# Recurrence of the mixer: next step's products moved into the present one, products spread over four quadrants

### Which function is being tuned?

```python
def step(s, inp):
    r_t, w_t, k_t, v_t, aa_t, bb_t = inp
    sa = jnp.einsum('dbhij,dbhj->dbhi', s, aa_t)
    s = s * w_t[..., None, :] + sa[..., :, None] * bb_t[..., None, :] + v_t[..., :, None] * k_t[..., None, :]
    y_t = jnp.einsum('dbhij,dbhj->dbhi', s, r_t)
    return s, y_t
# first over 256 context tokens (only the state is kept), then over 256 latent tokens
state, ys = lax.scan(step, state0, xs)
```

### Which lines change?

For every step `front` (the sB products) is issued behind the U product of the step before, ahead of its state update; only between the context and the latent part does it follow the update. The sK products, the turned operands and the query products move into gaps of the levels. X and its transpose are no longer added together: the transpose (X0) is built up in a PSUM bank, and ScalarE copies it after every level; X1 is still added by VectorE. Products of direction 1 are written turned, so that the interleaved products of both directions use four quadrants. Waits in a level are for both directions at once. Some products for the latent half move ahead of the first step. In the expert stage a number of semaphores is reused from the first block in place of new ones; no work of it changes. The core of the diff:

```diff
+    for name, width in (("sA", 3), ("sB", 1), ("sK", 1), ("sV", 1), ("tB", 1), ("tK", 1), ("tV", 1), ("MP", 1), ("MQ", 1), ("NQ", 2),
                         ("XX", 2), ("T1", 1), ("G0", 1), ("U", 1), ("state0", 1)):
         w = width * DN * C2
...
+    def both_ways(product, signal=None, last_only=False):
+
+        for c in range(NC):
             for d in range(DIRS):
                 mm = product(d, c)
-                if signal and c == last and (d or per_direction):
+                if signal and c == NC - 1 and (d or not last_only):
                     mm.then_inc(g[signal].sem, g[signal].one())
...
+    def front(turn):
+
+        def pairs(d, c):
+            dc = d * NC + c
+            return halves(chunk(d, c), g["sB"][:, dc, :], g["sA"][:, dc, 0:C2], turned=d == 1)
 
         def first(d, c):
             dc = d * NC + c
...
+            return halves(chunk(d, c, NC * C2), g["sA"][:, dc, 0:C2], g["sB"][:, dc, :], turned=d == 1)
+
+        pe.wait_ge(g["staged"].sem, g["staged"].at(turn, 1))
+        both_ways(pairs)
+        both_ways(first, "first_done", True)
+
+    def step(turn):
...
+        def turn_x1(d, c):
+            for lo in (0, 64):
+                to = 64 - lo if d else lo
+                mm = nc.tensor.matmul(chunk(4 + d, c)[to:to + 64], g["XX"][lo:lo + 64, d, 1, c, :],
+                                      ident[lo:lo + 64, lo:lo + 64], start=c == 0, stop=False, skip_group_check=True)
+            return mm
+
+        def t1(k):
+            return lambda d, c: halves(chunk(d, c), g["cut"][:, k, d * NC + c, :], g["XX"][:, d, 1, c, :], turned=d == 1)
+
+        def d1(d, c):
+            return halves(chunk(2 + d, c), g["XX"][:, d, 0, c, :], g["T1"][:, d * NC + c, :], turned=d == 1)
+
+        def d0(k):
+            return lambda d, c: halves(chunk(4 + d, c), g["T1"][:, d * NC + c, :], g["XX"][:, d, 0, c, :],
+                                       False, k == LEVELS - 1)
 
...
+        def u(d, c):
+            return halves(chunk(4 + d, c), g["XX"][:, d, 0, c, :], g["G0"][:, d * NC + c, :], turned=d == 1)
+
+        def between(k):
+
+            if k == 0:
+                if turn:
+                    pe.wait_ge(g["summed"].sem, g["summed"].at(turn - 1, 1))
+                else:
+                    pe.wait_ge(g["lora_out"].sem, g["lora_out"].at(None, 6))
+                both_ways(keys, "pairs_done")
+            if k == 1:
+                pe.wait_ge(g["pairs_out"].sem, g["pairs_out"].at(turn, 4))
+                if lat:
+                    both_ways(more, "more_done")
+                if turn == 2:
+                    lora(1, 3, 6)
+            if k == 2:
+                if lat:
+                    pe.wait_ge(g["more_out"].sem, g["more_out"].at(i, 2))
+                if turn == 2:
+                    pe.wait_ge(g["lora_out"].sem, g["lora_out"].at(None, 8))
+                pe.wait_ge(g["state_ready"].sem, g["state_ready"].at(turn, 0))
+                both_ways(g0_state, "g0_done", True)
+            if k == 3:
+                pe.wait_ge(g["g0_done"].sem, g["g0_done"].at(turn, 1))
+                pe.wait_ge(g["tok_out"].sem, g["tok_out"].at(turn, 2))
+                both_ways(g0_keys, "g0_done")
+            if k == 4:
+                pe.wait_ge(g["g0_out"].sem, g["g0_out"].at(turn, 2))
+                if keep_state:
+                    both_ways(state_keys)
+                if lat:
+                    both_ways(out_state, "y_step", True)
+
+        for k in range(LEVELS):
+
+            if k == 0:
+                pe.wait_ge(g["x_ready"].sem, g["x_ready"].at(turn, 2))
+                both_ways(turn_x1, "x1_turned")
+            else:
+                if k > 1:
+                    pe.wait_ge(g["tok_out"].sem, g["tok_out"].at(turn, 2 * (k - 1)))
+                if k < 4:
+                    both_ways(by_token(("sV", "sB", "sK")[k - 1]))
+                pe.wait_ge(g["x_next"].sem, g["x_next"].at(turn, 2 * k))
+            pe.wait_ge(g["levels_cut"].sem, g["levels_cut"].at(turn, 2 * k + 2))
+            both_ways(t1(k), "t_done")
+            between(k)
+            pe.wait_ge(g["t_out"].sem, g["t_out"].at(turn, 2 * k + 2))
+            if k == 0:
+                pe.wait_ge(g["x0_set"].sem, g["x0_set"].at(turn, 2))
+                if lat:
+                    pe.wait_ge(g["y_kept"].sem, g["y_kept"].at(i, 0))
+                if turn == 0:
+                    pe.wait_ge(g["lora_out"].sem, g["lora_out"].at(None, 5))
+                if turn == 1:
+                    pe.wait_ge(g["kk_held"].sem, g["kk_held"].at(None, 2))
+                if turn == 2:
+                    pe.wait_ge(g["lora_out"].sem, g["lora_out"].at(None, 7))
+            else:
+                pe.wait_ge(g["x0_out"].sem, g["x0_out"].at(turn, 2 * k))
+            if k < LEVELS - 1:
+                both_ways(d1, "d_done")
+            both_ways(d0(k), "x0_done")
+
+        pe.wait_ge(g["x0_out"].sem, g["x0_out"].at(turn, 2 * LEVELS))
+        both_ways(u, "u_done")
         if turn == 0:
...
+            lora(1, 2, 2)
+        if keep_state and turn != STEPS - 1:
+            front(turn + 1)
         pe.wait_ge(g["u_out"].sem, g["u_out"].at(turn, 2))
         if keep_state:
-            both_ways(state_rates, end, "s_done", True)
+            both_ways(state_rates, "s_done")
         else:
...
+            pe.wait_ge(g["y_step"].sem, g["y_step"].at(i, 1))
+            both_ways(out_keys)
+            both_ways(out_rates, "y_step")
+        if turn == STEPS - 1:
+            front(turn + 1)
...
+    pe.wait_ge(g["p_out"].sem, g["p_out"].at(None, CTX_CHUNKS + 20))
+    pe.wait_ge(g["lora_out"].sem, g["lora_out"].at(None, 4))
+    lora(1, 0, 2)
+    lora(1, 1, 6)
+    front(0)
+    g["first_done"].n = 0
+    for turn in each_turn(g, 2 * STEPS, SCAN):
+        step(turn)
...
+        def keep_x0(k):
+            for d in range(DIRS):
+                act.wait_ge(g["x0_done"].sem, g["x0_done"].at(turn, 2 * k + d + 1))
+                nc.scalar.activation(g["XX"][:, d, 0].rearrange("p c w -> p (c w)"), flat[4 + d][:, 0:NC * C2], ACT.Copy).then_inc(
+                    g["x0_out"].sem, g["x0_out"].one())
+
         for k in range(LEVELS):
+            if k:
+                keep_x0(k - 1)
             for d in range(DIRS):
-                if (k, d) == (0, 1):
-                    take_values(1)
-                act.wait_ge(g["t_done"].sem, g["t_done"].at(turn, 2 * k + d + 1))
+                act.wait_ge(g["t_done"].sem, g["t_done"].at(turn, 2 * k + 2))
                 nc.scalar.activation(direction("T1", d), flat[d][:, 0:NC * C2], ACT.Copy).then_inc(
                     g["t_out"].sem, g["t_out"].one())
-                if not lat:
-                    aside(i, k, d)
-            if k == 1:
-                for d in range(DIRS):
+            for d in range(DIRS):
+                if 1 <= k < 4:
+                    nc.scalar.activation(direction(("tV", "tB", "tK")[k - 1], d), flat[d][:, NC * C2:2 * NC * C2],
+                                         ACT.Copy).then_inc(g["tok_out"].sem, g["tok_out"].one())
+                if k == 3:
                     act.wait_ge(g["g0_done"].sem, g["g0_done"].at(turn, d + 2))
                     nc.scalar.activation(direction("G0", d), flat[6 + d][:, 0:NC * C2], ACT.Copy).then_inc(
                         g["g0_out"].sem, g["g0_out"].one())
+                if not lat:
+                    aside(i, k, d)
+        keep_x0(LEVELS - 1)
         for d in range(DIRS):
             act.wait_ge(g["u_done"].sem, g["u_done"].at(turn, d + 1))
-            nc.scalar.activation(direction("U", d), flat[d][:, 0:NC * C2], ACT.Copy).then_inc(
+            nc.scalar.activation(direction("U", d), flat[4 + d][:, 0:NC * C2], ACT.Copy).then_inc(
                 g["u_out"].sem, g["u_out"].one())
+        if turn == 1:
+            for part in range(2):
+                take_lora(1, 2, 2, part)
         if lat:
             for d in range(DIRS):
-                act.wait_ge(g["y_step"].sem, g["y_step"].at(i, d + 1))
+                act.wait_ge(g["y_step"].sem, g["y_step"].at(i, d + 2))
                 t0 = i * C2 if d == 0 else (STEPS - 1) * C2 - i * C2
                 ins = nc.scalar.activation(g["yy"][:, d * NC:(d + 1) * NC, bass.ds(t0, C2)],
-                                           flat[4 + d][:, 0:NC * C2].rearrange("p (n w) -> p n w", n=NC), ACT.Copy)
+                                           flat[2 + d][:, 0:NC * C2].rearrange("p (n w) -> p n w", n=NC), ACT.Copy)
...
+    def start_inverse(turn):
+
+        dve.wait_ge(g["first_done"].sem, g["first_done"].at(turn, 1))
         for d in range(DIRS):
...
+            v.tensor_tensor(g["MP"][:, d * NC:(d + 1) * NC, :], flat[d][:, 0:NC * C2].rearrange("p (n w) -> p n w", n=NC),
+                            row(keep[:, d, 0:C2], NC), ALU.mult).then_inc(g["pairs_out"].sem, g["pairs_out"].one())
+        for d in range(DIRS):
+            x = g["XX"][:, d, 1]
```

(130 more changed lines are left out.)

279 lines of the change are left out of this document (61 added, 218 removed).

### What does the profiler show before the change?

One profiled execution on the slowest core, in us unless ns is written; L12 is line 12 of the kernel. 1 busy time (PEld: TensorE's weight loads), 2 busy tenths in 40 slices (PEclk: granted clock), 3 DMA queues, 4 the chain that ended last, 5 costly groups with the idle time before them and its releaser, 6 DMA issues.

```text
span 2744.5 us, 42039 instructions
## 1 busy us (share of the span) xinstructions
PE 2602.0 (95%) x18006; PEld 1724.2 (63%) x18006; DVE 960.9 (35%) x1993; ACT 563.6 (21%) x1071; POOL 148.3 (5%) x125
## 2 busy tenths in 40 slices
PE   7999999998999999999998789799999999999998
PEld 6867878887885887888877777433333333333333
DVE  1773463312377254313576653411111111111112
ACT  2100233301100223301333323111111111111112
POOL 0050000000041000000012220000000000000000
PEclk9999999999999999999999999899999999999999
DMA  6645323343554432335400002599999999999995
GB/s 228 215 167 201 114 101 123 123 154 127 183 209 160 165 111 92 123 138 194 173 14 3 4 4 93 236 426 428 428 428 428 428 428 428 428 428 428 428 428 252
DMA packets 135044, 636.06 MB, mean 232 GB/s; under 512 B 5136, under 2 KB 5408, under 8 KB 109152
## 3 DMA queue, kind: packets, MB, share of 16 engines
q1 hardware_dynamic: 133904, 629.78, 57.8%
q0 software_dynamic: 1008, 4.30, 0.4%
HBM read 633.01 MB, written 1.05 MB: 231 GB/s over the span
## 4 chain that ended last, share of the span: by engine, by line
PE 92%; DVE 4%; ACT 3%; issue 1%; DMA 1%; SPq 0%; ACTq 0%; DVEq 0%
PE bank L265 25%; PE bank L2540 17%; PE bank L2568 9%; PE bank L455 6%; PE bank L1402 5%; PE bank L477 4%; PE bank L286 4%; PE bank L1337 4%; PE bank L2502 2%; PE bank L2531 2%; PE bank L2488 2%; PE bank L1624 1%; PE bank L353 1%; PE bank L2560 1%; ACT hidT L2650 1%
## 5 line engine op out<-in xcount | busy, mean ns | idle before, releaser
L265 PE MATMUL bank<-hT,ring 128*128 128x256 f32 x3136 | 694.7, 382 | 13.0 <-DVE hT L706 13.0
L265 PEld LDWEIGHTS bank<-hT,ring 128*128 128x128 f32 x3136 | 596.3, 191 | 106.8 <-DVE hT L706 14.8
L2540 PE MATMUL bank<-ring,hsel 128*64 128x512 f32 x2112 | 462.0, 595 | 0.0
L2540 PEld LDWEIGHTS bank<-ring,hsel 128*64 128x64 f32 x2112 | 149.0, 137 | 311.5 <-issue 311.5
L2812 DVE TENSOR_SCALAR glu<-bank 128x256 f32<-128x256 f32 x66 | 28.0, 425 | 761.0 <-PE bank L2540 757.7
L2568 PE MATMUL bank<-ring,hidT 128*64 128x512 f32 x1024 | 226.8, 595 | 22.0 <-ACT hidT L2650 22.0
L1402 PE MATMUL bank<-ring 64*64 64x64 f32 (+1 forms) x5760 | 179.9, 230 | 42.1 <-DVE ring L2136 19.0
L739 DVE SCALAR_TENSOR_TENSOR a_buf<-v_pad,par,a_buf 128x256 f32<-128x256 f32 x480 | 215.8, 532 | 0.0
L1402 PEld LDWEIGHTS bank<-ring 64*64 64x64 f32 x5760 | 168.1, 141 | 54.4 <-issue 19.7
L2568 PEld LDWEIGHTS bank<-ring,hidT 128*64 128x64 f32 x1024 | 70.7, 137 | 156.0 <-issue 127.9
L2641 ACT ACTIVATE sig<-glu 128x256 f32<-128x256 f32 x66 | 27.5, 417 | 463.6 <-DVE glu L2812 463.6
(11 more groups left out here) (421 smaller groups left out, 2491.3 us busy)
## 6 DMA issues: line engine op xcount, KB each, us to landing
ring<-in_w SPq DMA_DIRECT2D x196, 2048.0 KB, 15.5
ring<-in_w_in SPq DMA_DIRECT2D x66, 2048.0 KB, 7.9
ring<-in_w_ada SPq DMA_DIRECT2D x12, 2048.0 KB, 8.1
ring<-in_w_ret_out SPq DMA_DIRECT2D x8, 2048.0 KB, 7.9
ring<-in_w_out SPq DMA_DIRECT2D x6, 2048.0 KB, 8.0
ring<-in_w_conv_out SPq DMA_DIRECT2D x4, 2048.0 KB, 8.5
ring<-in_w_attn_out SPq DMA_DIRECT2D x4, 2048.0 KB, 7.8
extra<-in_w SPq DMA_DIRECT2D x2, 2048.0 KB, 25.3
```

The lines of the kernel that those rows point to most:

```text
L265: mm = nc.tensor.matmul(out[:, j, :], w[:, k, col + j * P:col + (j + 1) * P], rhs[:, k, :], start=(k == 0), stop=(k == DC - 1))
L2540: mm = nc.tensor.matmul(half(flat[4 + b], side), g["hsel"][:, 2 * (j % 2) + k, j // 2, :], w[:, at:at + UNIT], start=False, stop=(j == 3 a ...
```

### How fast was the old version?

| what | value |
|---|---|
| time, median of 3 (lowest to highest) | 2744.94 us (2741.93 to 2745.86) |
| profiled execution, its time | 2746.3 us |
| its span | 2744.5 us |
| PE busy | 2602.0 us (95%) |
| DVE busy | 960.9 us (35%) |
| ACT busy | 563.6 us (21%) |
| POOL busy | 148.3 us (5%) |
| HBM read | 633.01 MB, 231 GB/s over the span |

### What happened to the run time?

| what | before | after |
|---|---|---|
| time, median (lowest to highest) | 2745.33 us (2741.93 to 2745.86), 4 runs | 2713.85 us (2709.6 to 2714.94), 4 runs |
| span of the profiled execution | 2744.5 us | 2711.8 us |
| first U copy of step 0 | 1450.44 | 1444.14 |
| first U copy of step 3 (last context step) | 1542.77 | 1524.29 |
| first U copy of step 7 (last latent step) | 1665.59 | 1634.06 |

The account below looks back on a forecast made before the run. The prediction took the recurrence's eight serial steps, alternating between TensorE, ScalarE and VectorE, as the bound. Latent steps 27 us plus context steps 17 minus 4 given back make 40 us less: 2705 us, between 2690 and 2722.

Parts of the forecast that it names:

- The 4.08 us for the wide pairs: Old step, between the last level's add and the next step's first add: wide pairs take 4.08 of 16.6 us.
- That nothing later hides it, and the expert stage moves as a whole: After the recurrence: the expert stage, streaming weights at 428 GB/s, keeps its length and starts earlier by the whole gain.
- The context steps, 30.8 to 26.5 us: Context steps of the recurrence: each falls from 30.8 to 26.5 us, 17 us less over four.
- The 4 us given back at the start and at the switch to latent: Products moved ahead of step 0 and the switch from context to latent cost about 4 us back.
- The latent steps, 30.8 to 24 us, 27 us over four: Latent steps of the recurrence: each falls by 6.8 us to 24 us, 27 us less over four.
- the last X0 copy, U and its copies: End of a new latent step: last X0 copy, U product and U copies take 2.3 us.
- the next first products and their masks: Between latent steps: the next step's sB products and their masks take 3.7 us.
- The five levels: Levels of a new latent step: five at 3.6 us each, 18 us.
- The price of level 0: First level of a new latent step: priced like every other level, at 3.6 us.
- The reused semaphores in the expert stage: Expert stage: reusing semaphores changes the time by zero.
- The way to a slower kernel: Every level: added X0 copies (0.38 us each) and joint waits make a step 31.5 us, kernel 2751 us; slower 0.03.

### Why was the prediction right in its sum, and where a step of it missed?

**The main cause.** The kernel became 31.5 us faster because products were moved out of the serial part of each step of the recurrence, between the copy of U and the first level's add of the next step, and because four places of the array kept the levels, which took them in, from growing by as much (the increments of X0 and the two products with the state stayed in two places). Over the four latent steps that serial part fell from 57.8 to 34.5 us while the rest grew from 65.0 to 75.3; over three context steps it fell from 36.1 to 24.7 us and the rest from 56.3 to 55.5. Either alone is not enough as far as it was tried. With every product of the recurrence in its own 64 partitions (two places of four) and nothing else changed, the new order took 2743.7 us, no less than the kernel before: over the four latent steps the serial part was 40.9 us, nearly as short, but the rest 80.9. That kernel also puts in two places what the kernel before already had in four, so its 29.9 us are the worth of four places in the new order, not the part of the gain that their wider use brought. Four places with the old order was not run.

**What is smaller or open in it.** Issuing the next step's first products ahead of the state update is worth about 4.5 us (2718.3 us with them behind it). The granted clock has a share: the kernel before had 27 us of its recurrence at half clock (a granted clock of 0.50 from 1584.0 to 1587.4, for one), the kernel after none, and such 3.4 us cost about 1.5, so some 12 us of the gain may be the clock's. The 4.08 us for the wide pairs, which the prediction read for the old step, were such a case (0.50 from 1546.5 to 1549.9). In three of the four latent steps the fall came right after TensorE had stood idle for 2.1 us; but the kernel after waits for up to 2.5 us too and keeps the full clock there, so what held its clock up stays open.

**That nothing later hides it, and the expert stage moves as a whole: held.** From the last latent U to the end it took 1078.9 us before and 1077.7 after.

**The context steps, 30.8 to 26.5 us: held.** Three of them took 92.3 us before and 80.2 after, 26.7 each.

**The 4 us given back at the start and at the switch to latent: not seen.** The first U came 6.3 us earlier (0.4 of it won ahead of the recurrence), which is more than one context step's gain of 4, and the first latent step gained 3.4 us, as much as the second.

**The latent steps, 30.8 to 24 us, 27 us over four: missed.** This step failed. From the last context U to the last latent one it took 109.8 us in place of 122.8, 13.1 less, so a step takes 27.4 us (30.7 before) and not 24. Two of the three terms held in the second latent step: the last X0 copy, U and its copies took 2.2 us (2.3 was said), the next first products and their masks 3.4 us (3.7). The five levels took 21.3 us where 5 x 3.6 = 18 was said. That price (product 0.7, copies 0.8, increments 1.6, token product 0.5) is one of a chain, with TensorE free whenever the chain calls. The trace shows TensorE standing for up to 1.6 us after every 126 to 128 matmul records, until 1.2 to 1.5 us after a packet of its own instructions has ended, and a latent step has 64 records more than before (3744 against 3520 in the stretch) because the transpose of X1 and the sB products with the queries became products of their own. Moving two VectorE operations out of the chain did not shorten the latent part (110.7 us), 224 records fewer took 5.5 us off it, 448 more added 13.1: 3.75 to 3.79 us for 128 records in all three. The page on instruction fetch in the Trainium skill (Runtime: NRT & Kernel Launch, "Instruction fetch mechanics") calls the crossing mostly hidden; that holds with all products in two places, where 128 records take 4.16 us and no stop is left, and not here.

**The price of level 0** was too low as well, 3.6 us for any level: from the last identity add to the first level's add it was 5.4 us in the first latent step, as VectorE did the state's sum and decay (0.74 and 1.82 us), the copy of X0 and the sK masks ahead of it. But this did not set the latent time: with the decay taken out of the way the latent part stayed at 110.7 us, and three context steps fell from 80.2 to 78.1.

**The reused semaphores in the expert stage: priced at zero, without a reason given, and nothing contradicts it.** Behind the last U it took 1078.9 and 1077.7 us. They were not tried alone.

**The way to a slower kernel,** ScalarE's added copies: ScalarE's busy time in the latent part rose from 29.7 to 39.8 us, and it still sat waiting for TensorE (36.2 us before the X0 copies alone). TensorE waited for it for 5.8 us in all, against 16.3 us in the stops. So the loss did not come.

So the time, 2713.85 us against 2705, lay within the range in part by luck: the latent term was 14 us too good, and what comes ahead of the latent part, said to win 13 us, won 18.5. Faster came true, by 1.1% where 1.5% was said.

What stays open: of the 3.7 us for a block, the packet itself is 0.9 to 1.4, the time from its end to TensorE's going on 1.2 to 1.5, and the rest lies ahead of it. What sets these, and whether a packet can be asked for earlier, no run shows.

### What carries over to other kernels?

When a chain of small products is to be made faster, cut a step in two at its serial part and compare both halves: here the part from U to the first level fell by 5 us and the levels grew by 1.5, because the moved products had to go somewhere. Count TensorE's instructions as well as its time: here 128 matmul records with their weight loads could not be had in less than about 3.7 us on average, so products that were quicker in four places (0.68 us for 32 against 1.10) only helped down to that. A look at whether idle times named "issue" lie a constant number of records apart tells it at once. Once that sets the pace, leave out products or merge them; a shorter wait on VectorE bought nothing here in the latent steps. And look at the granted clock of each stretch before the gain is given to the edit.

### What did the runs show of the hardware that was not expected?

- TensorE stopped for up to 1.9 us at every 126 to 128 matmul records in latent steps where such a block lasts 3.75 us on average; with all products in two places, at the same number of instructions and 4.16 us for a block, it did not stop. In the latent stretch of the kernel after, the 29 packets of the instruction queue took 0.9 to 1.4 us each, so the transfer alone is not the 3.7 us.
- At half clock (0.50 granted) the same 160 matmul records took 6.1 us, 3.4 of them at that clock, and 4.57 at full clock.
- The two decay operations of VectorE (128x256) took 1.82 us together while GpSimd cut the levels in the same microseconds, 1.36 us when moved behind the first adds, where GpSimd ended during them, and 0.76 us in the kernel before, when GpSimd was idle.
- 64x64 products spread over four places: 32 records in 0.68 us, the same number in two places 1.10 us. The Trainium skill (TensorEngine Tiling (Array Packing), section "Tiling Modes") says that different tiles can run weight loads and matmuls in parallel; these rows agree.
